# Fetching each split weight block in two transfers of 512 KB, with a semaphore for each

## The edit

A split block's transfer of 1 MB becomes two of 512 KB, one for each half of the block (1024 columns, 4 KB of each partition). The first signals the semaphore of before, the second a new one. ScalarE waits for the first alone ahead of the first high part, and for the second ahead of the second. The blocks of the conditioning weights, the ring and the condition for a free buffer stay as they are.

```diff
         raw_full = [sem(f"raw_full{i}") for i in range(RING)]
+        second_full = [sem(f"second_full{i}") for i in range(RING)]
...
+        def half_landed(eng, n, half):
+
+            if half == 0:
+                eng.wait_ge(raw_full[n % RING], 16 * (n // RING + 1))
+            elif ORDER[n] in SPLIT_OF:
+                eng.wait_ge(second_full[n % RING], 16 * len([m for m in range(n % RING, n + 1, RING) if ORDER[m] in SPLIT_OF]))
+
         def raw_landed(eng, n):
-            eng.wait_ge(raw_full[n % RING], 16 * (n // RING + 1))
+            for half in range(2):
+                half_landed(eng, n, half)
...
                 for n in range(lo, hi):
                     slot_free(n)
-                    sp.dma_start(raw[:, n % RING, :], I["stream"][n, :, 0:BLOCK]).then_inc(raw_full[n % RING], 16)
+                    if ORDER[n] in SPLIT_OF:
+                        sp.dma_start(raw[:, n % RING, 0:D], I["stream"][n, :, 0:D]).then_inc(raw_full[n % RING], 16)
+                        sp.dma_start(raw[:, n % RING, D:], I["stream"][n, :, D:BLOCK]).then_inc(second_full[n % RING], 16)
+                    else:
+                        sp.dma_start(raw[:, n % RING, :], I["stream"][n, :, 0:BLOCK]).then_inc(raw_full[n % RING], 16)
...
-                raw_landed(act, n)
+                half_landed(act, n, half)
                 sc.activation(w_hi[:, (2 * s + half) % HALVES, :], raw[:, n % RING, half * D:(half + 1) * D], ACT.Copy)\
                   .then_inc(hi_ready, 1)
```

## The computation

```python
def trunk(x, c, ...):
    for l in range(DEPTH):                      # DEPTH = 2
        sh1, sc1, gt1, sh2, sc2, gt2 = adaln(c, w_ada[l], b_ada[l])   # silu(c) @ w_ada, six parts of 1024
        h = rmsnorm(x, g_mix[l]) * (1 + sc1) + sh1
        out = even_mixer(h, ...) if l % 2 == 0 else odd_mixer(h, ...) # w_in, mixing, w_out
        x = x + gt1 * out
        h = rmsnorm(x, g_ffn[l]) * (1 + sc2) + sh2
        f = jnp.square(jax.nn.relu(h @ w_ffn1[l])) @ w_ffn2[l]        # 1024 -> 4096 -> 1024
        x = x + gt2 * f
    return rmsnorm(x, g_final), ...
```

## Where the time went without the edit

| | |
|---|---|
| time of the kernel, median of 3 runs | 451.02 us (450.48 to 456.04) |
| time of the profiled execution | 452.68 us |
| its span on the slowest core (core 7) | 451.1 us |
| spans of the eight cores | 446.1 to 451.1 us |
| TensorE, VectorE, ScalarE busy | 81%, 65%, 55% |
| bytes moved by DMA, mean | 144.52 MB, 320 GB/s |

### One profiled run, no edit

One profiled execution on the slowest core, in us unless ns is written; L12 is line 12 of the kernel. 1 busy time (PEld: TensorE's weight loads), 2 busy tenths in 40 slices (PEclk: granted clock), 3 DMA queues, 4 the chain that ended last, 5 costly groups with the idle time before them and its releaser, 6 DMA issues.

```text
span 451.1 us, 6967 instructions; the slowest of 8 cores (446.1 to 451.1 us)
## 1 busy us (share of the span) xinstructions
PE 367.6 (81%) x2265; PEld 266.3 (59%) x2265; DVE 291.0 (65%) x379; ACT 248.9 (55%) x323; POOL 25.1 (6%) x45
## 2 busy tenths in 40 slices
PE   1474999988666989999899687867857989999893
PEld 0132679755435768777676265545625868778672
DVE  0326568875415878787885347747625788887894
ACT  1104472664216686776863527406236887776872
POOL 8200007300000000000000000000000000000000
PEclk9985899999966999999999979988986999999998
DMA  7999999999999999999999999999999999999911
GB/s 208 331 334 325 347 336 338 343 328 331 331 338 344 334 343 340 336 339 332 338 335 341 342 348 339 337 336 330 340 341 347 336 335 337 336 349 335 339 68 47
DMA packets 20693, 144.52 MB, mean 320 GB/s; under 512 B 2361, under 2 KB 2489, under 8 KB 3505
## 3 DMA queue, kind: packets, MB, share of 16 engines
q1 hardware_dynamic: 20434, 143.42, 94.2%
q0 software_dynamic: 224, 0.66, 0.4%
HBM read 142.88 MB, written 1.18 MB: 319 GB/s over the span
## 4 chain that ended last, share of the span: by engine, by line
DMA 53%; PE 29%; DVE 7%; ACT 5%; issue 3%; SPq 1%; DVEq 0%; ACTq 0%
DMA raw<-in_stream 53%; PE psum L498 16%; DVE w_lo L916 4%; PE psum L467 4%; PE psum L589 3%; ACT w_hi L700 2%; PE psum L513 1%; PE psum L442 1%; PE psum L454 1%; SPq L365 1%; PE psum L669 1%; ACT h L744 1%; DVE h_lo L1006 0%; DVE stat L930 0%; DVE h L1099 0%
## 5 line engine op out<-in xcount | busy, mean ns | idle before, releaser
L916 DVE TENSOR_TENSOR w_lo<-raw,w_hi 128x1024 fp32r<-128x1024 f32 x172 | 203.3, 1222 | 69.6 <-ACT w_hi L700 66.8
L700 ACT ACTIVATE w_hi<-raw 128x1024 fp32r<-128x1024 f32 x172 | 174.2, 1053 | 108.6 <-DMA raw<-in_stream 90.8
L498 PE MATMUL psum<-w_hi,h_hi 128*128 128x512 f32 x248 | 104.3, 421 | 31.5 <-DVE w_lo L916 30.9
L498 PE MATMUL psum<-w_lo,h_hi 128*128 128x512 f32 x248 | 101.1, 408 | 0.0
L498 PE MATMUL psum<-w_hi,h_lo 128*128 128x512 f32 x248 | 100.8, 406 | 0.0
L467 PE MATMUL psum<-raw,cT 128*32 128x256 f32 x768 | 57.7, 442 | 31.3 <-DMA raw<-in_stream 31.3
L498 PEld LDWEIGHTS psum<-w_hi,h_hi 128*128 128x128 f32 x248 | 49.2, 199 | 53.3 <-issue 43.4
L467 PEld LDWEIGHTS psum<-raw,cT 128*32 128x32 f32 x768 | 25.3, 121 | 59.7 <-issue 50.6
L498 PEld LDWEIGHTS psum<-w_hi,h_lo 128*128 128x128 f32 x248 | 49.0, 198 | 11.1
L498 PEld LDWEIGHTS psum<-w_lo,h_hi 128*128 128x128 f32 x248 | 49.2, 199 | 9.4
L498 PE MATMUL psum<-w_hi,ft_hi 128*128 128x512 f32 x96 | 38.7, 404 | 6.9 <-DVE ft_lo L1006 6.9
(11 more groups left out here) (117 smaller groups left out, 243.2 us busy)
## 6 DMA issues: line engine op xcount, KB each, us to landing
raw<-in_stream SPq DMA_DIRECT2D x134, 1024.0 KB, 30.3
x<-in_x SPq DMA_DIRECT2D x1, 512.0 KB, 8.3
ws_t<-in_ws_t SPq DMA_DIRECT2D x1, 512.0 KB, 26.6
out_y<-xn SPq DMA_DIRECT2D x2, 256.0 KB, 2.2
slot<-in_slot SPq DMA_DIRECT2D x1, 485.0 KB, 35.5
w_pool<-in_w_pool SPq DMA_DIRECT2D x1, 256.0 KB, 25.4
hist<-in_hist SPq DMA_DIRECT2D x1, 192.0 KB, 35.7
out_state<-hist POOLq DMA_DIRECT2D x1, 192.0 KB, 7.2
```

Source lines behind the costliest of these rows:

```text
L498: mm = nc.tensor.matmul(out[:, b, :], act[a][:, k0 + kk, :], w[c][:, piece * BANK:(piece + 1) * BANK], start=(first and kk == 0 and i == 0 ...
L700: sc.activation(w_hi[:, (2 * s + half) % HALVES, :], raw[:, n % RING, half * D:(half + 1) * D], ACT.Copy)\
L916: dv.tensor_tensor(w_lo[:, buf, :], raw[:, n % RING, half * D:(half + 1) * D], w_hi[:, buf, :].bitcast(F32), ALU.subtract).then_inc(lo_rea ...
```

## Forecast, written ahead of the run

The prediction took the weight stream, at about 338 GB/s until near 430 us, to bound the kernel. From 451.0 us it took 0.5 for the earlier end and added 1.0 for the extra transfers: 451.5 us, range 448.2 to 457.0.

## Timing with the edit

The kernel now needs 2.2% more time.

With the change the kernel takes 462.1 us (median of 4 runs, 461.97 to 465.34), against 452.79 us of the kernel before on the same chip: the ratio is 1.0217, 95% interval 1.0130 to 1.0304. It is slower by some 9 us; whether that is over 2% the interval leaves open. Measured a second time the two kernels stood at 465.2 and 455.69 us, ratio 1.0177 (1.0085 to 1.0270).

A forecast was written before the change was run, and what follows sets the result against it.

The forecast's parts named there:

- the bound: Whole weight stream: DMA engines busy nine tenths or more until near 430 us, at about 338 GB/s.
- what an earlier landing is worth: Tail after the last blocks: first half lands about 1.5 us ahead, end moves up 0.4 to 0.6 us, perhaps 1.
- the price of the added packets: Weight stream: 86 more transfers, 11,008 more packets, priced at 10 to 15 ns per extra transfer, about 1 us.
- The other side: Slices 2 to 5: 1.1% dip as price of small transfers, 86 cost 10.5 us, 461 us; over 2% slower, chance 0.08.

## Looking back

### Why the prediction was wrong

It forecast 451.5 us, no change within 2%, in a range of 448.2 to 457.0 us. The change made the kernel slower by about 2% (462.1 against 452.79 us; measured a second time 465.2 against 455.69 us).

**The main cause.** The weight stream sets the time, and the change makes each packet of it half as long: a transfer of 1024 columns moves 4 KB of each partition where the whole block moved 8 KB. (A packet is one contiguous piece that a DMA engine moves.) A packet has a cost that doesn't shrink with it. Undisturbed, the traces' packets of 8, 4 and 2 KB take 309, 159 and 84 ns (medians), so that the same 8 KB take 309, 318 or 336 ns: 9 ns for each packet more. With one transfer and one semaphore for each block as before, but in packets of 4 KB, the kernel alone took 1.15% longer (459.30 us, interval 0.8 to 1.5%), and in packets of 2 KB 4.43% longer (473.59 us). On the cores with a mean granted clock of 0.90 or more the two took 6.4 and 21.2 us longer than the kernel before. With 4 KB there are 11,008 packets more, which over 16 DMA engines are 688 on each; at 9 ns that is 6.2 us of a stream that has no idle time to hide them in, and with 2 KB, three times as many, it is 18.6 us. (In these kernels gaps of 128 or 64 bytes lie between the pieces in HBM; no run tried the gaps alone, but the packets' cost leaves little for them.) The Trainium skill states such a cost in "DMA: Bandwidth & Descriptors", section "Why small descriptors are slow (HBM only)": a fixed overhead of about 3 cycles for each packet. Its section "Bandwidth" has a minimum of about 10.5 ns for each packet, from a 4 KB transfer in 64 packets that GpSimd issued. These traces agree that the cost is fixed, put it at 9 ns, and show that it matters at 4 KB; no run here shows a count of cycles.

**The second cause, of uneven size.** The halves lie in HBM as 4 KB out of every 8.25 KB, and each transfer reads only one of them. With each half dense, and all else as in the changed kernel, the kernel took 461.75 us against 465.2 us on the same chip, 3.45 us less (ratios to the kernel before 1.0123 and 1.0177), and the mean packet 198 instead of 201 ns. On the cores with a granted clock of 0.90 or more the two lay 5.2 us apart (455.8 and 461.0 us). When the change was first measured such cores took 458.1 us, only some 2.5 us above the dense kernel, and the rate, 331 to 333 GB/s, was no lower. Why the strided reading is slower, and why not always by as much, was not tried.

**What was right: the bound, and what an earlier landing is worth.** The prediction said that the stream bounds the kernel, that an earlier high part brings no byte in sooner, and that the end gains 0.4 to 0.6 us, perhaps 1. The DMA share is 1.00 before and after. With ScalarE made to wait for both halves, 142 MB had landed at 435.5 us, against 435.3 us with the earlier start in its second trace. The end came 15.1 us after the last weight packet in the kernel before, 14.7 and 14.8 us after it with the change, and 15.8 us after it with the change but for the earlier start: a gain of 0.3 to 0.4 us over the kernel before, as forecast, though hardly clear of the scatter of 0.4 to 0.8 us between the cores of one trace.

**The step that failed: the price of the added packets.** The sum had "10 to 15 ns for each extra transfer", about 1 us in all. The prediction counted the 11,008 added packets and then priced the 86 added transfers. The figure of 10 to 15 ns is close to the 9 ns that a packet was measured to cost; taken 688 times on each engine, as the packets come, it is 7 to 10 us. In place of the 1 us, packets of 4 KB alone cost 5.2 us by the ratio. The undisturbed packets of 4 KB were in the trace of before (medians 159 and 309 ns), in the loads of the token rows and the masked weights; the argument used slices of the rate instead, 334 against 338 GB/s, a scatter too coarse to show such a price.

**The other side had the time, but not the reason.** The rival in the prediction named 461 us, by 0.12 us for each of 86 transfers. That it came near is luck, for transfers as such are not the price: with two transfers for each split block, each over half of the partitions with packets of 8 KB, the kernel took 0.40% longer (interval 0.01 to 0.80%), 1.8 us of some 9, and 0.9 us longer on the cores with a granted clock of 0.90 or more.

**A rival from the trace of after.** The queue is shallower (20 us from issue to landing for 30), since SyncE's issue itself now holds the transfers back. The kernel before with a ring of 8 blocks had a queue of 20.7 us and still moved 337 GB/s from 100 us on, after the one stretch in which the ring ran dry. So a queue of that depth does not lower the rate; and with the DMA share at 1.00 nothing shows that the longer issues of SyncE cost time.

Of the loss, then, the packets of 4 KB make over half: 1.15% by themselves, 6.4 us on the cores with a granted clock of 0.90 or more. The added transfers cost about 0.9 us there, and the earlier start gives back 0.3 to 0.4 us; all three together, from dense halves, came to 1.25%, 6.2 to 6.4 us. The strided order added some 2.5 us in one measurement and 5.2 us in the other.

### What to carry to other kernels

In a kernel that is bound by its stream, price a change to the transfers by the packets it makes, not by the transfers or their size: bytes of a contiguous run on one partition, count of runs, and the fixed cost of one, spread over the DMA engines. First see what an earlier landing is worth: with ten blocks in the queue it is worth the end of the stream alone, here 0.3 to 0.4 us. Where a half must land first all the same, dense halves avoid the strided part but not the packets' part (1.25% was left). Dividing a block by partitions kept the packets long and cost 0.40%, but in that run ScalarE still waited for both parts; starting work on one part of the partitions was not tried.

### What the runs showed of the hardware

- The median data packet takes 309 ns for 8 KB, 159 for 4 KB, 84 for 2 KB; with all eight cores streaming the means are 386, 198 to 201 and 102 ns, so that 8 KB take 386, 396 to 402 or 408 ns. The waiting does not hide the cost of the added packets.
- The Trainium skill's rule in "DMA: Bandwidth & Descriptors", section "Rules for kernel authors", is 128 partitions and at least 1 MiB for each DMA. Here the length of the packets counted for more than the size of the transfer: two of 512 KB in packets of 8 KB, each over 64 partitions, cost 0.40%, one of 1 MB over 128 partitions in packets of 4 KB 1.15%.
- The time from issue to landing went from 30.3 us to 23.8 us in the kernel with one transfer and 4 KB packets, and to 18.5 us with 2 KB, with the same ring of 11 blocks: the more packets a block had, the less stood in the queue. SyncE's issue of a transfer, 0.33 us before (median), took 2.9 us for the split blocks in the kernel with one transfer and 4 KB packets.
